# Moving table loads, weight cuts and bank-freeing work on ScalarE and VectorE in a two-block transformer kernel

### What does this kernel compute?

```python
x = first_block(x, ...)      # mla -> mlp -> swa -> mlp, layer norms between
# second_block, on the result:
h = rms_norm(x, norm1_g)
p_rwkv, p_sb, q_mem, gate_logits = split(h @ w_in)
y_a = rwkv7_branch(p_rwkv, ...)          # chunked delta-rule recurrence, 8 heads
y_b = stick_breaking_branch(p_sb, ...)   # softplus, reversed cumulative sum, exp
y_m = memory_branch(q_mem, mem, ...)     # softmax over 256 memory rows, 4 heads
merged = sum(sigmoid(gate_logits) * (ys @ w_branch))
x = x + merged @ w_out
x = x + conv_ffn(x, norm2_g, w_up, conv_w, conv_b, w_down)
```

### What was edited?

Seven places of work move; nothing is computed in another way. (1) Function tables are loaded by one-element activations set ahead: the root's at the start and in the second inversion, the exponential's after the first query's cut, tanh's ahead of the recurrence. (2) In the last turns of the sliding-window attention the cuts for the output shares stand behind the evacuation of the output, and the root's table moves one turn back. (3) TensorE takes the share of the last head pair but one in two halves, one before and one after the last output. (4) The exponentials of the recurrence are spread over three projections. (5) The mixing matrices of the recurrence are made in two groups around a fill, and another fill is split around a statistic. (6) VectorE drains the two last y spreads in two turns and ahead of the cut. (7) In the memory attention VectorE takes scores and normalisations before or between cuts.

```diff
+def shares_last(turn):
+    return sorted(turn, key=lambda k: k[0] == "w")
...
 # TensorE
-            def gather(stage, n, hi, lo, first, last, it=None, per=0):
-                slot_start(n, it, per)
-                for t in range(2):
+            def gather(stage, n, hi, lo, first, last, it=None, per=0, halves=(0, 1)):
+                if 0 in halves:
+                    slot_start(n, it, per)
+                for t in halves:
...
+            def swa_share(h, halves):
+                wait_drained(pe, ("swa", ("o", h)))
+                gather("swa", SLOT["swaqo"] + SWA_SLOT[("w", h)], oh[:, h, :], ol[:, h, :], h == 0, h == DC - 1, halves=halves)
...
                     close_result(last, key)
+                    if h == DC - 1:
+                        swa_share(h - 1, (1,))
+                elif h == DC - 2:
+                    swa_share(h, (0,))
                 else:
-                    wait_drained(pe, ("swa", ("o", h)))
-                    gather("swa", SLOT["swaqo"] + SWA_SLOT[key[1]], oh[:, h, :], ol[:, h, :], h == 0, h == DC - 1)
+                    swa_share(h, (0, 1))
...
-            whole_mats(0)
+            whole_mats(0, WHOLE_MATS[0:4:2])
             fill(2, (1,))
+            whole_mats(0, WHOLE_MATS[4::2])
...
             fill(3)
+            fill(4, (0,))
             bank = open_result(("sbqstat", 0))
...
-            fill(4)
+            fill(4, (1,))
...
 # ScalarE
+            def table(func, src=None):
+                own.link(act_fn(stat[:, 1, T - 1:T], par[:, 0:1] if src is None else src, func, scale=0.0))
+
             def root_table():
-                own.link(act_fn(norm_column("table", 1), par[:, 0:1], ACT.Sqrt, scale=0.0))
+                table(ACT.Sqrt)
+
+            act.wait_ge(sig("large_set"), 1)
+            table(ACT.Sqrt, of_tokens("large", 1))
...
                 cuts("swaqo", SWA_SLOT[("q", j)])
+                if j == 0:
+                    table(ACT.Exp)
                 swa_query(j)
             for p, turn in enumerate(SWA_TURNS):
-                if p == 8:
+                if p == 9:
                     root_table()
...
-                for kind, h in turn:
+                for kind, h in shares_last(turn):
                     if kind == "q":
...
             cuts("memkb", 2)
+            table(ACT.Tanh)
...
                 elif j == 10:
                     act.wait_ge(sig("cum_ready"), 1)
-                    for c in range(8):
+                    for c in range(4):
                         act_fn(ep[:, c, :], cum[:, c, :], ACT.Exp, scale=-KAPPA, bias=mid[:, 0, c:c + 1])
                 elif j == 11:
+                    for c in range(4, 8):
+                        act_fn(ep[:, c, :], cum[:, c, :], ACT.Exp, scale=-KAPPA, bias=mid[:, 0, c:c + 1])
+                elif j == 12:
                     for c in range(8):
                         last = act_fn(em[:, c, :], cum[:, c, 1:129], ACT.Exp, scale=KAPPA, bias=mid[:, 1, c:c + 1])
...
                     fill_evac(i)
+                    if (tc, l) == (1, 1):
+                        root_table()
...
 # VectorE
-                for kind, h in turn:
+                for kind, h in shares_last(turn):
                     if kind == "o":
...
+                if t in (2, 3):
+                    y_spread(t)
                 for key, i in SB_FILLS.items():
                     if key[1] == t and i < 24:
                         fill_cut(i)
-                if t == 3:
-                    y_spread(2)
-                    y_spread(3)
...
+            memory_scores(0)
+            memory_scores(1)
+            normalise("mem", 0, wide)
+            for i in MEM_TURNS[0]:
+                fill_cut(i)
+            normalise("mem", 1, wide)
+            memory_scores(2)
+            for i in MEM_TURNS[1] + MEM_TURNS[2]:
+                fill_cut(i)
+            memory_scores(3)
+            normalise("mem", 2, wide)
+            dve.wait_ge(sig("y_hi"), 1)
+            minus(yl[:, 0:4, :], yy[:, :, :], yh[:, 0:4, :]).then_inc(sig("y_cut"), 1)
```

More of the change, by code:

```diff
@@ L428, in norm_column @@
         def norm_column(name, width=2):
-            first = {"sum": 0, "square": 4, "mean": 8, "spare": 10, "var": 12, "rstd": 14, "shift": 16, "table": 18}[name]
+            first = {"sum": 0, "square": 4, "mean": 8, "spare": 10, "var": 12, "rstd": 14, "shift": 16}[name]
             return stat[:, 0, first:first + width]
@@ L1071, in block_mats, with whole_mats @@
                                     close_result(last, (f"mat{tc}", (m, g)))
-            def whole_mats(tc):
+            def whole_mats(tc, which=WHOLE_MATS[::2]):
                 pe.wait_ge(sig("factors"), 1)
-                for m, left, right in (("kk", k_, kk), ("rb", aa, r_), ("rk", k_, r_)):
+                for m, _ in which:
+                    left, right = {"kk": (k_, kk), "rb": (aa, r_), "rk": (k_, r_)}[m]
                     banks = [open_result((f"mat{tc}", (m, g))) for g in range(2)]
@@ L2552, in _, with memory_scores @@
             own.link(ts(hst[:, 1, 0:8], hst[:, 1, 0:8], -P ** -0.5, None, ALU.mult))
[L2553 to L2562, removed]
+            def memory_scores(h):
+                negative_scores("mem", h, wide, [hst[:, 1, 4 * b + h:4 * b + h + 1] for b in range(2)], [C("causal", 1, P).broadcast_to([P, T])] * 2,
+                                of_tokens("large", 1))
+            memory_scores(0)
[11 more added lines that the diff above has]
+            minus(yl[:, 0:4, :], yy[:, :, :], yh[:, 0:4, :]).then_inc(sig("y_cut"), 1)
+            for t in range(3, 7):
+                if t == 4:
+                    normalise("mem", 3, wide)
+                key = ("mem", ("o", t - 3))
+                dve.wait_ge(sig("memo_hi"), t - 2)
+                drain(minus(yl[:, 8 + t - 3, :], work[RESULT[key] % 4][:, 0:T], yh[:, 8 + t - 3, :]), key)
                 for i in MEM_TURNS[t]:
                     fill_cut(i)
-                if t == 1:
-                    dve.wait_ge(sig("y_hi"), 1)
-                    minus(yl[:, 0:4, :], yy[:, :, :], yh[:, 0:4, :]).then_inc(sig("y_cut"), 1)
             for j in range(FILLED_GATES, 24):
```

### What does the profiler show before the change?

One profiled execution on the slowest core, in us unless ns is written; L12 is line 12 of the kernel. 1 busy time (PEld: TensorE's weight loads), 2 busy tenths in 40 slices (PEclk: granted clock), 3 DMA queues, 4 the chain that ended last, 5 costly groups with the idle time before them and its releaser, 6 DMA issues.

```text
span 1112.8 us, 22412 instructions
## 1 busy us (share of the span) xinstructions
PE 1080.2 (97%) x8339; PEld 976.5 (88%) x8339; DVE 758.2 (68%) x1301; ACT 644.6 (58%) x1148; POOL 9.9 (1%) x25
## 2 busy tenths in 40 slices
PE   6999999999999899999989999999999999999998
PEld 6978999999887689999979988898889989999997
DVE  5877655557886675555776775636764868877776
ACT  5876555444676664555458853434566447666663
POOL 1000000000000000000000000000000000000000
PEclk9999999999999999999999999999999999999999
DMA  9636665656465256655655432212235654655662
GB/s 350 199 130 208 207 183 183 183 187 187 172 214 146 96 170 188 184 183 185 184 176 164 135 130 80 58 59 77 77 122 167 189 186 132 199 187 183 186 191 95
DMA packets 49170, 181.76 MB, mean 163 GB/s; under 512 B 5536, under 2 KB 5696, under 8 KB 48208
## 3 DMA queue, kind: packets, MB, share of 16 engines
q1 hardware_dynamic: 46512, 168.32, 47.8%
q0 software_dynamic: 1584, 7.63, 2.2%
q10 hardware_dynamic: 1008, 4.89, 1.1%
HBM read 179.74 MB, written 1.07 MB: 162 GB/s over the span
## 4 chain that ended last, share of the span: by engine, by line
PE 84%; DVE 7%; ACT 5%; issue 2%; DMA 1%; DVEq 0%; ACTq 0%; SPq 0%
PE acc L706 27%; PE work L669 12%; PE work L673 12%; PE work L672 12%; PE acc L669 3%; PE acc L672 3%; PE acc L673 3%; DVE wlo L1979 2%; ACT whi L1407 2%; PE work L1169 1%; PE work L1148 1%; PE work L786 1%; DVE res L2002 1%; DMA sqr<-x_t 1%; DMA raw<-weights 1%
## 5 line engine op out<-in xcount | busy, mean ns | idle before, releaser
L1979 DVE TENSOR_TENSOR wlo<-raw,whi 128x1024 fp32r<-128x1024 f32 x319 | 388.9, 1223 | 170.5 <-ACT whi L1407 169.3
L1407 ACT ACTIVATE whi<-raw 128x1024 fp32r<-128x1024 f32 x319 | 335.7, 1056 | 127.9 <-PE acc L706 84.9
L669 PE MATMUL work<-xh,whi 128*128 128x256 f32 x1104 | 313.8, 284 | 5.2 <-DVE xl L1989 4.0
L672 PE MATMUL work<-xl,whi 128*128 128x256 f32 x1104 | 311.3, 282 | 0.0
L673 PE MATMUL work<-xh,wlo 128*128 128x256 f32 x1104 | 311.0, 282 | 0.0
L669 PEld LDWEIGHTS work<-xh,whi 128*128 128x128 f32 x1104 | 209.2, 189 | 14.8 <-issue 4.9
L672 PEld LDWEIGHTS work<-xl,whi 128*128 128x128 f32 x1104 | 208.9, 189 | 3.5
L673 PEld LDWEIGHTS work<-xh,wlo 128*128 128x128 f32 x1104 | 209.5, 190 | 0.0
L706 PE MATMUL acc<-whi,hl 128*128 128x512 f32 x344 | 108.0, 395 | 0.0
L706 PE MATMUL acc<-wlo,hh 128*128 128x512 f32 x344 | 108.0, 395 | 0.0
L706 PE MATMUL acc<-whi,hh 128*128 128x512 f32 x344 | 108.0, 395 | 0.0
(11 more groups left out here) (442 smaller groups left out, 1568.0 us busy)
## 6 DMA issues: line engine op xcount, KB each, us to landing
raw<-weights SPq DMA_DIRECT2D x319, 512.0 KB, 3.6
gb<-ln_rows POOLq DMA_DIRECT2D x4, 1024.0 KB, 6.8
memraw<-mem_t ACTq DMA_DIRECT2D x1, 1024.0 KB, 15.1
x<-mem_tok ACTq DMA_DIRECT2D x1, 1024.0 KB, 18.1
x<-x_tok ACTq DMA_DIRECT2D x1, 1024.0 KB, 7.9
qlat<-bias_scratch POOLq DMA_DIRECT2D x1, 1024.0 KB, 10.3
qlat<-bias_scratch POOLq DMA_DIRECT2D x4, 256.0 KB, 4.2
out_tok<-res SPq DMA_DIRECT2D x4, 256.0 KB, 2.1
```

Source lines behind the costliest of these rows:

```text
L669: a = mm(dst, whi[:, n % RING, col], hi, start=start, stop=False, skip_group_check=shared)
L672: mm(dst, whi[:, n % RING, col], lo, start=False, stop=False, skip_group_check=shared)
L1407: act_fn(whi[:, n % RING, :], raw[:, n % RING, :], ACT.Copy).then_inc(cut_hi, 1)
L1979: tt(wlo[:, n % RING, :], raw[:, n % RING, :], whi[:, n % RING, :].bitcast(F32), ALU.subtract).then_inc(cut_lo, 1)
```

### How long did it take before?

| what | before |
|---|---|
| time, median of three runs | 1117.21 us |
| profiled execution | 1114.62 us, span 1112.8 us |
| TensorE matmul busy | 1080.2 us, 97% |
| VectorE busy | 758.2 us, 68% |
| ScalarE busy | 644.6 us, 58% |
| one cut of a slot: ScalarE whi, VectorE wlo | 1056 ns, 1223 ns |

### What was predicted before the run?

The prediction took TensorE, busy for 97% of the span, to bound the kernel. Gains of 2.7 + 1.2 + 0.8 = 4.7 us off 1117.2 us gave a forecast of 1112.6 us, range 1109.2 to 1116.2 us.

### Faster or slower?

Change in run time: -0.76%.

The changed kernel takes 1107.87 us (median of 4 runs, 1107.54 to 1108.26) against 1115.89 us for the kernel before in the same set of runs; the ratio is 0.9924, with a 95% interval of 0.9909 to 0.9940. Nineteen later runs of the kernel before gave a median of 1115.76 us (1113.22 to 1117.76), so the 1117.21 us from which the prediction counted lay high.

The account below looks back on a forecast made before the run.

Parts of the forecast that it names:

- TensorE bounds the kernel and only its waits count: Whole kernel: TensorE is busy for 97% of the span, so at most its idle 32.6 us of 1112.8 us can return.
- The other moves (tables, exponentials in thirds, split fills) are worth 0.8 us: Tanh and root tables, exponentials in thirds, split fills: they meet waits of 0.2 to 0.6 us each, counted as 0.8 us.
- The memory attention gives 1.2 of its 2.0 us: Memory attention: TensorE waits 2.0 us for two normalised probabilities behind two VectorE cuts; reordering was counted as 1.2 us.
- The sliding-window stage gives 2.7 us: Sliding-window attention: about 1.6 us from low-part waits, most of 1.2 us from an earlier exponential table; some 2.7 us together.
- The root's table at the start gives nothing: First stage: loading the root table at the start gains nothing, since ScalarE waits for VectorE's reciprocal beyond the load.
- The strongest way to slower: Several turns: later weight cuts leave TensorE waiting 1.22 us each; three make about 1121 us; chance of slower 0.06.
- The level: Whole kernel: the starting time of 1117.2 us, from which the forecast took off its 4.7 us.

### Why was the prediction wrong?

The change is faster because TensorE, which sets the pace all the way, lost its waits for ScalarE and VectorE in three stages: with the recurrence and stick-breaking part alone put back the kernel took 1111.10 us, with the memory attention alone put back 1110.76 us, and with the sliding-window stage alone put back 1110.06 us, against 1107.87 us. The direction was right, and so was the mechanism, but for one new wait behind the sliding-window attention. The terms of the sum were mis-sized: 0.8, 1.2 and 2.7 us were forecast for these three parts, 4.7 us in all, and putting each back cost 3.2, 2.9 and 2.2 us, where the whole change gave 8.0 us.

- *TensorE bounds the kernel and only its waits count.* This held: its busy time is 1080.2 us before and 1080.7 us after, while the span fell by 6.8 us.
- *The other moves (tables, exponentials in thirds, split fills) are worth 0.8 us.* This step failed by most. The trace of before had six waits in the recurrence and the stick-breaking part, of 0.6, 0.5, 0.4, 0.4, 0.4 and 0.2 us, and the prediction took a third of their sum. The lead of TensorE grew by 2.5 us behind the first of them (from 1.56 to 4.08 us), and putting these moves back cost 2.7 us of span and 3.2 us of time.
- *The memory attention gives 1.2 of its 2.0 us.* This term was too small: the waits went in full, the lead grew by 2.4 us, and with the old order both came back, 2.0 us in all; nothing later absorbed them, and the kernel took 2.9 us more. The discount had no row behind it.
- *The sliding-window stage gives 2.7 us.* The stage itself gave 2.8 us, but the step failed in taking that as what reaches the end: behind the layer norm 1.05 us were left. A weight cut of VectorE stands ahead of the residual in both kernels. Before, it ended as the last share did; now the share came 2.8 us earlier and the cut only 1.8 us, so the residual started at 380.34 us, about 1 us after the last share had been issued, and TensorE's wait rose from 1.71 to 2.81 us. With that one cut placed behind the norm's scaling the wait fell to 0.80 us and the next product started 2.6 us earlier. The rest of the loss, 0.8 us, is the clock, which was at 0.50 after the wait. That the cut lagged comes, by the trace, from the root's table load: the prediction counted moving it as a gain, but it now stands ahead of the cut's high part on ScalarE and held it up by 1.0 us. No run moves the load alone.
- *The root's table at the start gives nothing.* This held: the first keys of the latent attention started at 31.33 us before and 31.48 us after, since ScalarE waits for VectorE's reciprocal, which ended at 27.77 us before (26.02 + 1.75 us), later than the load (27.57 us). The Trainium skill, "ScalarE: Activation LUTs", section "What ACT_TABLE_LOAD costs", gives one load as about 1283 ns, the same for every set of functions; the trace agrees, with a mean of 1283 ns in each of its groups of loads. What a load is worth was decided by who waited behind it: this one took nothing from the end, while the exponential's gave 1.15 us.
- *The strongest way to slower: later cuts, each of which leaves TensorE waiting 1.22 us.* No such wait appeared. A cut did stand in the way once, but ahead of VectorE's own residual.
- *The level.* The sum was taken off 1117.21 us (4.7 us off that are 1112.5 us; the prediction wrote 1112.6 us), while further runs put the kernel before at 1115.76 us. From there 4.7 us end at 1111.1 us, still 3.2 us above what was measured, so the high level made 1.5 us of the miss and the terms the rest. A range moved down by as much would have begun at 1107.75 us, just below the 1107.87 us measured.

Left open: about 0.7 us of the 6.8 us of span belong to none of the three parts, and lie within what the clock does from one execution to the next: at 0.50 instead of 1.00 behind one wait it cost 0.8 us.

### What carries over to other kernels?

Where one engine is busy for 97% of the span, list its waits stage by stage and count each in full when the work in front of it moves away; six waits of 0.2 to 0.6 us were worth as much together as any of the larger ones. Then follow each gain to the next point where the engines meet: work that ended in time for a late step shows up there when the step comes early, as one cut of 1.22 us did ahead of a layer norm. A table load or a cut is worth moving only where its engine is what the busy engine waits for, and the place it is moved to needs the same look: one load moved a turn back stood ahead of that very cut.

### What did the runs show of the hardware?

The clock of TensorE did not follow the length of a wait alone; what brought it down is not shown. After the same wait of 2.81 us the transposes ran at a granted clock of 0.50 (1.2 GHz) in the changed kernel, ten of them in 2.37 us, and at 1.00 (2.4 GHz) in the kernel with the recurrence put back, ten in 1.28 us. At the norm that opens the second block TensorE waited 3.25 us both in the changed kernel and in the one with VectorE's last cut placed behind the norm's scaling; the ten transposes behind it took 1.68 us in the first and 1.28 us in the second, and the granted clock in 580 to 584 us was 0.88 and 1.00. In that second kernel the clock fell to 0.62 in 746 to 750 us, with TensorE busy for all of that stretch; it had done 32 products of 32 columns just before, but the changed kernel did the same products (745.34 to 749.00 us) and stayed at 1.00 through them and behind them. The Trainium skill, "TensorE: Matmul & The Clock Gate", section "What's actually happening", says that the chip's look at activity runs freely and does not start with the kernel; that agrees with the same wait ending at 1.00 and at 0.50. Repeated runs of the kernel before lay between 1113.22 and 1117.76 us, so that a change of 2 us needs its trace beside its times.
